# A hybrid recurrent, latent-attention and expert trunk: norm by rows beside the output projection, probabilities as stationary operand, the projection's first unit inside the last heads

## The diff under test

TensorE: the key product is made for two heads at once, with 128 stationary columns instead of 64. The values of a group go to a bank of their own and the key product no longer waits for their copy. In the weighting the transposed probabilities are stationary and the values, with a column of ones beside each head, move with 65 columns; so the result has tokens in rows and its last column is the sum of the probabilities. VectorE divides once for four heads, by a reciprocal of that column, and four transposes turn the four heads' output back. The probabilities of a head are four transposes instead of five; the score matmul of 272 columns becomes two of 144 and 128. The first six of the eight row blocks of the projection's first unit are issued at step 16 (four of them) and step 19 (two).

Behind the projection: no sums of squares by TensorE. For every unit of the projection TensorE turns two row blocks of h into rows and adds their router products, with h as stationary operand and the router's weights scaled by the norm's gain; ScalarE copies the rows and takes their squares with a row sum; VectorE multiplies rows by the gain. The norm's factor per token is applied to the logits and to the rows at the end. The turn of the normed rows by TensorE is gone. The scaling of the probabilities by GpSimd and VectorE is gone.

```diff
+PROB_AT = (0, 160)
+PROB_COLS = 160 + T
...
+        o_rows = [Region(split_at + 4 * (3072 * n + 2560)).sb(f"o_rows{n}", [P, NO, 4 * VH]) for n in range(2)]
...
+        v_sb = probs_r.sb("v_sb", [P, 2, NT, 4, VH + 1])
+        prob = probs_r.sb("prob", [P, 3, PROB_COLS])
+        probT = probs_r.sb("probT", [P, 2, 4 * P])
...
-            return (B[2 * b][:, 0:KEYS_OF_FIRST], B[2 * b + 1][:, 0:T])[t]
+            return (B[b][:, 0:KEYS_OF_FIRST], B[b][:, KEYS_OF_FIRST:KEYS_OF_FIRST + T])[t]
+        def outputs(t):
+            return (B[2], B[7])[t][:, 0:4 * (VH + 1)].rearrange("p (h n) -> p h n", h=4)
...
-            for j in range(HEADS):
-                pool.wait_ge(S("p_inv_ready"), j + 1)
-                b = j % 2
-                r = j % 3
-                pool.tensor_scalar(prob0[:, r, :], prob0[:, r, :], p_inv[:, b, 0:1], None,
-                                   ALU.mult).then_inc(S("prob_ready"), 1)
...
+            def o_hi(g):
+                act.wait_ge(S("o_turned"), g + 1)
+                act.activation(a_hi[:, 2 * g:2 * g + 2, 0:T2], B[3].rearrange("p (k n) -> p k n", k=2),
+                               ACT.Copy).then_inc(S("o_hi_ready"), 1)
...
-            residual_scalar(act, "n3", "ao_added", U_AO, 1, OUT_COLS)
-            norm_std(act, "n3", KD, B[7], T2)
-            for i in range(2 * NO):
-                t, rows = i // 2, OUT_TILES[i // 2][1]
-                act.wait_ge(S("h_rows"), i + 1)
-                act.activation(acc[0:rows, t, HALVES[i % 2]], B[i][0:rows, :], ACT.Copy).then_inc(S("acc_set"), 1)
-            for i in range(2 * NO):
-                act.wait_ge(S("hf_rows"), i + 1)
-                act.activation(hf[:, i // 2, HALVES[i % 2]], B[i], ACT.Copy).then_inc(S("hf_ready"), 1)
+            o_hi(3)
+            def rows_in(q):
+                act.wait_ge(S("h_rows"), q + 1)
+                rows = B[2 + q % 2].rearrange("p (t n) -> p t n", t=NO)
+                act.activation(acc[:, :, 256 * q:256 * (q + 1)], rows, ACT.Copy).then_inc(S("acc_set"), 1)
+                for t in range(NO):
+                    last = act.activation(sq[:, 2 * (q % 2) + t, 0:T2], rows[:, t, :], ACT.Square,
+                                          accum_out=ss_parts[:, t, q:q + 1])
+                last.then_inc(S("rows_squared"), 1)
+            norm_table(act)
+            hi_of(act, U_AO + 2)
+            hi_of(act, U_AO + 3)
+            for q in range(4):
+                rows_in(q)
+            act.wait_ge(S("ss_summed"), 1)
+            act.activation(rs_rows[:, 1, :], rs_rows[:, 0, :], ACT.Sqrt, bias=eps, scale=1.0 / D)\
+                .then_inc(S("std_rows"), 1)
+            act.wait_ge(S("rs_rows"), 1)
+            for t in range(NO):
+                act.wait_ge(S("hf_gain"), 4)
+                act.activation(hf[:, t, :], hf[:, t, :], ACT.Copy, scale=rs_rows[:, 2, t:t + 1])\
+                    .then_inc(S("hf_ready"), 1)
...
+            def evacuate_outputs(g):
+                dve.wait_ge(S("weighted"), 4 * g + 4)
+                for t in range(NO):
+                    last = dve.reciprocal(p_inv[:, t, :], outputs(t)[:, :, VH])
+                link(last)
+                if g >= 2:
+                    dve.wait_ge(S("o_turned"), g - 1)
+                for t in range(NO):
+                    last = dve.tensor_tensor(o_rows[g % 2][:, t, :].rearrange("p (h n) -> p h n", h=4),
+                                             outputs(t)[:, :, 0:VH],
+                                             p_inv[:, t, :].unsqueeze(2).to_broadcast([P, 4, VH]), ALU.mult)
+                last.then_inc(S("o_evacuated"), 1)
+            def o_lo(g):
+                dve.wait_ge(S("o_hi_ready"), g + 1)
+                ks = slice(2 * g, 2 * g + 2)
+                dve.tensor_tensor(a_lo[:, ks, 0:T2], B[3].rearrange("p (k n) -> p k n", k=2),
+                                  a_hi[:, ks, 0:T2].bitcast(F32), ALU.subtract).then_inc(S("o_lo_ready"), 1)
...
+                if s >= 8 and s % 4 == 0:
+                    evacuate_outputs((s - 8) // 4)
                 if s and s < HEADS and s % 4 == 0:
                     evacuate_values(s // 4)
-                if 2 <= s < HEADS + 2:
-                    j, b = s - 2, s % 2
-                    dve.wait_ge(S("exp_done"), j + 1)
-                    if j >= 2:
-                        dve.wait_ge(S("prob_ready"), j - 1)
-                    dve.reciprocal(p_inv[:, b, 0:NO], p_sum[:, b, 0:NO]).then_inc(S("p_inv_ready"), 1)
-                    dve.wait_ge(S("p_inv_ready"), j + 1)
-                    dve.tensor_scalar(prob1[:, j % 3, :], prob1[:, j % 3, :], p_inv[:, b, 1:2], None,
-                                      ALU.mult).then_inc(S("prob1_ready"), 1)
...
+            def rows_gain(q):
+                dve.wait_ge(S("acc_set"), q + 1)
+                cols = slice(256 * q, 256 * (q + 1))
+                dve.tensor_tensor(hf[:, :, cols], acc[:, :, cols],
+                                  g_ffn[:, cols].unsqueeze(1).to_broadcast([P, NO, 256]), ALU.mult)\
+                    .then_inc(S("hf_gain"), 1)
+            def ao_add(q):
+                dve.wait_ge(S("w_used"), U_AO + q + 1)
+                for j in range(2):
+                    k = 2 * q + j
+                    dve.tensor_tensor(h[:, k, OUT_COLS], (B[4 + j] if q % 2 == 0 else B[j])[:, 0:T2], h[:, k, OUT_COLS],
+                                      ALU.add).then_inc(S("ao_added"), 1)
+            ao_add(0)
+            lo_of(dve, U_AO + 2)
+            ao_add(1)
+            dve.wait_ge(S("g_ffn_landed"), 16)
+            rows_gain(0)
+            lo_of(dve, U_AO + 3)
+            ao_add(2)
+            rows_gain(1)
+            ao_add(3)
+            rows_gain(2)
+            dve.wait_ge(S("rows_squared"), 4)
+            dve.tensor_reduce(rs_rows[:, 0, :], ss_parts[:, :, :], AX.X, ALU.add).then_inc(S("ss_summed"), 1)
+            rows_gain(3)
+            dve.wait_ge(S("std_rows"), 1)
+            dve.reciprocal(rs_rows[:, 2, :], rs_rows[:, 1, :]).then_inc(S("rs_rows"), 1)
+            dve.wait_ge(S("rs_rows"), 1)
             dve.wait_ge(S("logits_psum"), 1)
-            link(dve.tensor_copy(logit[:, :, :], B[6][:, 0:16].rearrange("p (t e) -> p t e", t=2)))
+            for t in range(NO):
+                last = dve.tensor_scalar(logit[:, t, :], B[6 + t][:, 0:N_EXPERTS], rs_rows[:, 2, t:t + 1], None,
+                                         ALU.mult)
...
+        def turn_outputs(pe, g):
...
+            for k in range(2):
+                for t in range(NO):
+                    last = pe.transpose(B[3][:, 256 * k + P * t:256 * k + P * (t + 1)],
+                                        o_rows[g % 2][:, t, P * k:P * (k + 1)], ident)
+            last.then_inc(S("o_turned"), 1)
...
+                first, second = scores(b, 0), scores(b, 1)
+                q0, q1 = q_head[0:n, b, 0:P], q_head[0:n, b, P:T2]
+                pe.matmul(first, q0, k_head[0:n, b, 0:KEYS_OF_FIRST], start=True, stop=True)
+                pe.matmul(second[:, 0:T - P], q1, k_head[0:n, b, P:T], start=True, stop=True)
+                pe.matmul(second[:, T - P:T], q1, k_head[0:n, b, 0:P], start=True,
+                          stop=True).then_inc(S("scored"), 1)
...
+            def ao_blocks(q, ks, block_ready=lambda k: None):
+                u = U_AO + q
+                wh, wl = blocks_of(u % 2, 2048, KD)
+                if ks[0] == 0:
+                    pe.wait_ge(S("w_lo_ready"), u + 1)
+                    if q >= 2:
+                        pe.wait_ge(S("ao_added"), 2 * (q - 1))
+                for k in ks:
+                    block_ready(k)
+                    for j, bank in enumerate(ao_banks(q)):
+                        cols = slice(P * j, P * (j + 1))
+                        last = three(pe, bank[:, 0:T2], wh[:, k, cols], wl[:, k, cols], a_hi[:, k, 0:T2],
+                                     a_lo[:, k, 0:T2], k == 0, k == KD - 1)
+                if ks[-1] == KD - 1:
+                    last.then_inc(S("w_used"), 1)
...
-                            o = (B[4][0:rows, 0:256], B[5][0:rows, 0:256], B[4][0:rows, 256:512])[t]
+                            o = (B[3][:, 0:256], B[5][0:16, 256:512], B[3][:, 256:512])[t]
...
-                        pe.wait_ge(S("v_ready"), g + 1)
-                    for k in range(KC):
-                        c0 = hh * (NOPE + VH)
-                        last = three(pe, B[4][0:NOPE, 0:T], kh[:, k, c0:c0 + NOPE], kl[:, k, c0:c0 + NOPE],
-                                     c_hi[:, k, :], c_lo[:, k, :], k == 0, k == KC - 1)
-                    last.then_inc(S("kq_psum"), 1)
+                    if hh % 2 == 0:
+                        c0 = hh * NOPE
+                        for k in range(KC):
+                            last = three(pe, B[4][:, 0:T], kh[:, k, c0:c0 + P], kl[:, k, c0:c0 + P], c_hi[:, k, :],
+                                         c_lo[:, k, :], k == 0, k == KC - 1)
+                        last.then_inc(S("k_psum"), 1)
...
```

(172 more changed lines are left out.)

76 lines of the change are left out of this document (38 added, 38 removed).

## What the kernel has to compute

```
# queries: 256 tokens; keys: 272 positions (16 meta + 256); block-causal mask by chunk of 64
q (64 + 32 rope), k (64 + 32 rope shared), v (64)        # per head, from latents of 384 and 256
s = (q_nope @ k_nope.T + q_pe @ k_pe.T) / sqrt(96)
o = softmax(where(mask, s, -1e30)) @ v                   # 16 heads x 64 = 1024
h = h + o @ w_o                                          # 1024 x 1024
hf = h * rsqrt(mean(h*h) + 1e-6) * norm_ffn[1]
logits = hf @ w_router                                   # 8 experts
top_v, top_i = top_k(logits, 2); gates = softmax(top_v)
h = h + sum_e gate_e * (silu(hf @ w1[e]) * (hf @ w3[e])) @ w2[e]     # 1024 -> 3584 -> 1024
out = rmsnorm(h, norm_final)[16:]
```

## The kernel as it stood

| | us |
|---|---|
| median of 3 runs (lowest, highest) | 1496.08 (1496.02, 1498.72) |
| the profiled execution's own time | 1498.41 |
| span of its profile | 1496.6 |
| TensorE busy | 1441.0 (96%) |
| VectorE busy | 1181.4 (79%) |
| ScalarE busy | 1013.9 (68%) |
| mean granted TensorE clock | 0.98 |

### Its profile

How to read it: one execution, slowest core, us unless ns; L and a number is a source line. 1 busy time by engine, 2 the same in 40 slices (tenths; PEclk the granted TensorE clock), 3 DMA queues, 4 the chain that set the end, 5 groups by cost and what they waited for, 6 DMA issues and landing times.

```text
span 1496.6 us, 21553 instructions
## 1 busy us (share of the span) xinstructions
PE 1441.0 (96%) x7586; PEld 1218.4 (81%) x7586; DVE 1181.4 (79%) x1407; ACT 1013.9 (68%) x1286; POOL 39.9 (3%) x45
## 2 busy tenths in 40 slices
PE   9999999977988999999999999999999999999995
PEld 8899999976658788788888888878888888888884
DVE  7866665476643789888898888888888888888895
ACT  6866664344542777777777777777777777777773
POOL 0000000000110000000000000000000000001000
PEclk9999999988988899999999999999999999999998
DMA  8435556453120799999999999999999999999990
GB/s 275 141 113 169 176 185 208 152 174 115 57 85 14 263 370 356 371 378 366 362 387 371 368 364 371 373 354 374 376 351 381 377 347 383 377 363 366 394 367 30
DMA packets 211817, 426.64 MB, mean 285 GB/s; under 512 B 7985, under 2 KB 63793, under 8 KB 211761
## 3 DMA queue, kind: packets, MB, share of 16 engines
q1 hardware_dynamic: 208704, 415.36, 77.1%
q0 software_dynamic: 2912, 10.49, 1.8%
q10 hardware_dynamic: 144, 0.06, 0.0%
HBM read 420.11 MB, written 5.77 MB: 285 GB/s over the span
## 4 chain that ended last, share of the span: by engine, by line
PE 89%; DVE 4%; ACT 4%; issue 2%; DMA 1%; DVEq 0%; ACTq 0%; POOL 0%; POOLq 0%
PE bank L772 21%; PE bank L774 21%; PE bank L773 21%; PE bank L408 6%; PE bank L409 6%; PE bank L410 6%; PE bank L710 2%; PE bank L470 1%; PE bank L510 1%; PE bank L1839 1%; PE bank L1822 1%; PE bank L1823 1%; ACT m_hi L645 1%; DVE m_lo L651 1%; DMA raw<-in_rnn_w_in 1%
## 5 line engine op out<-in xcount | busy, mean ns | idle before, releaser
L651 DVE TENSOR_TENSOR m_lo<-m_raw,m_hi 128x1024 fp32r<-128x1024 f32 x672 | 790.5, 1221 | 108.0 <-ACT m_hi L645 107.8
L645 ACT ACTIVATE m_hi<-m_raw 128x1024 fp32r<-128x1024 f32 x672 | 674.1, 1053 | 230.4 <-PE bank L774 230.4
L772 PE MATMUL bank<-m_hi,xe_hi 128*128 128x512 f32 x896 | 358.4, 400 | 2.1 <-issue 2.1
L773 PE MATMUL bank<-m_lo,xe_hi 128*128 128x512 f32 x896 | 354.0, 395 | 0.0
L774 PE MATMUL bank<-m_hi,xe_lo 128*128 128x512 f32 x896 | 354.0, 395 | 0.0
L772 PEld LDWEIGHTS bank<-m_hi,xe_hi 128*128 128x128 f32 x896 | 169.2, 189 | 39.8 <-issue 2.2
L774 PEld LDWEIGHTS bank<-m_hi,xe_lo 128*128 128x128 f32 x896 | 169.0, 189 | 39.8
L773 PEld LDWEIGHTS bank<-m_lo,xe_hi 128*128 128x128 f32 x896 | 169.3, 189 | 37.9
L772 PE MATMUL bank<-m_hi,gt_hi 128*128 128x512 f32 x448 | 178.1, 398 | 1.0 <-DVE gt_lo L840 1.0
L774 PE MATMUL bank<-m_hi,gt_lo 128*128 128x512 f32 x448 | 177.1, 395 | 0.0
L773 PE MATMUL bank<-m_lo,gt_hi 128*128 128x512 f32 x448 | 176.8, 395 | 0.0
(11 more groups left out here) (264 smaller groups left out, 1438.2 us busy)
## 6 DMA issues: line engine op xcount, KB each, us to landing
m_raw<-in_moe_w SPq DMA_DIRECT2D x336, 1024.0 KB, 5.9
raw<-in_ffn_w SPq DMA_DIRECT2D x22, 1024.0 KB, 5.1
raw<-in_ffn_w SPq DMA_DIRECT2D x8, 1408.0 KB, 6.1
raw<-in_rnn_w_in SPq DMA_DIRECT2D x7, 1024.0 KB, 9.5
raw<-in_attn_w_out SPq DMA_DIRECT2D x4, 1024.0 KB, 5.0
y_rows<-y_rows POOLq DMA_DIRECT2D x7, 512.0 KB, 6.3
raw<-in_rnn_w_out SPq DMA_DIRECT2D x3, 1024.0 KB, 5.1
raw<-in_q_w_up SPq DMA_DIRECT2D x4, 576.0 KB, 5.5
```

The source lines that it names most:

```text
L645: act.activation(m_hi[:, u % SPLIT, cols], m_raw[:, u % RAW, cols], ACT.Copy).then_inc(S("m_hi_ready"), 1)
L651: dve.tensor_tensor(m_lo[:, u % SPLIT, cols], m_raw[:, u % RAW, cols], m_hi[:, u % SPLIT, cols].bitcast(F32), ALU.subtract).then_inc(S("m_ ...
L772: pe.matmul(o, xh, wh, start=first, stop=False)
L773: pe.matmul(o, xh, wl, start=False, stop=False)
```

## A guess before measuring

The prediction took TensorE at full clock to bound the heads, with a chain of latencies behind them. Savings of 8 + 3 + 2 + 10 = 23 us gave 1473 us, range 1464 to 1482.

## Timing with the edit

New time over old: 0.9906, so faster.

The changed kernel takes 1483.28 us as the median of 4 runs (1482.52 to 1484.25), against 1497.4 us (1496.02 to 1499.05) for the kernel before. The ratio is 0.9906, with a 95% interval of 0.9888 to 0.9923: about 14 us less, where 23 us less were forecast.

What follows compares the result with a forecast made beforehand.

Steps and rivals of the forecast that it cites:

- The heads: Attention heads, bound by TensorE: 0.5 us a head, 8 us in all, plus 3 us from the key product's wait.
- The weighting: In each head: ten records limited by weight loads at about 0.13 us each, 1.3 us instead of about 1.5.
- the halved key product: In the heads: half of the key product goes, about 0.37 us a head.
- the key product's wait for the copy of the values: In the heads: this wait, about 1 us a group, goes, saving 3 us.
- The last heads and the projection: From 427.94 us on: early projection matmuls against a longer end, net gain 1 to 3 us, projection itself even.
- 36 early projection matmuls: In the last heads: they fit TensorE's idle time of some 4 us, and the projection loses 4.3 us.
- The serial end: After the last four heads: the end waits for their division, turn and split, costing 3 us.
- The routing: Behind the projection, 18.1 us: about 6 us plus 2.5 us of hidden routing remain, saving 9 to 10 us.
- The strongest way to slower: In the heads: gaps around 65-column matmuls drop the clock to 0.5, kernel about 1540 us; slower was given 0.03.

## Afterwards

### Why the forecast was 9 us too good

The changed kernel took 1483.28 us, 0.9906 of the kernel before (0.9888 to 0.9923); 1473 us had been forecast, with a range of 1464 to 1482. The direction held. The main cause of the 14 us that were gained is the row norm beside the projection: put alone on the old attention it took 1487.16 us, 11.5 us less than the kernel before, run beside it. The new attention gained 9.7 us by step 15 of the heads, and 5.0 us were lost again before the projection ended: about 3.4 because TensorE ran at half its clock for 20 us instead of 10, and some 1.6 that are lost at equal time at half clock too. With TensorE's waits in those steps filled by matmuls that nothing uses, the clock stayed up and the kernel took 1475.34 us.

**The heads: 11 us forecast, 9.7 measured.** The scores of step 15 start at 417.27 instead of 427.00 us. The weighting was priced at ten records of 0.13 us, 1.3 us, against the old 1.5. No run shows that price: a pair of records takes 0.36 us where the number of rows changes from the pair before, and 0.17 to 0.22 us where it does not and nothing is waited for, so nine of the twelve weightings by step 15 take 1.48 us and three, behind a gap of 0.14 us, take 1.72. That is as much as before, 1.51 and 1.55 us; the 0.2 us a head that was forecast did not come. What paid were the halved key product and the key product's wait for the copy of the values, 1.10 us in each group before and gone after: a group of four heads takes 19.6, 20.3 and 19.6 us instead of 22.7. TensorE stayed the bound, busy for 19.4 of the 19.6 us of a group. The Trainium skill, "TensorE: Matmul & The Clock Gate", section "LDWEIGHTS (loading the stationary operand)", says that a weight load takes its time by columns and not by rows; the trace of the changed kernel agrees: the loads of the weighting take 182 ns with 16 rows and 188 to 192 ns with 128 rows of the same 128 columns. In the kernel before, loads of 64 columns took 130 to 135 ns.

**The last heads and the projection: 2 us gain forecast, 5.0 us loss measured. This is the step that failed.** The forecast let 36 early projection matmuls, 4.3 us, fill idle time of the last four steps, charged 3 us for the last division, turn and split, and took the projection itself as even. These figures give 1.3 us; the 2 us that went into the sum are the middle of a stated 1 to 3 us. The serial end came as forecast: division, turn, copy and split take 0.77, 1.13, 0.61 and 0.70 us one behind the other before the projection goes on. But every piece was priced at the clock of the heads. In the trace the clock is at half from about 427 to 447 us, before the change from 437 to 447 us. That costs about 3.4 us: with only the first wait filled the time at half clock is 10.2 us, as in the kernel before, and the stretch from step 15 to the end of the projection takes 45.0 us, where the changed kernel took 48.4 and the kernel before 43.4. The other 1.6 us are lost at equal time at half clock. Half of them is the projection, which was not even: the row norm put alone on the old attention, again with 10.2 us at half clock, lengthened the stretch to 44.2 us. What lost the remaining 0.8 us was not separated. With all the waits filled the stretch takes 40.9 us, 2.5 us less than before. That looks like the forecast's gain and is none at equal clock: the 43.4 us hold 10.2 us at half clock, which by half of TensorE's busy time from 437 to 447 us, 9.2 us, I estimate at 4.6 us.

The placement of the early matmuls did not fit the idle time either. Twenty-four of them, 2.9 us, stood in front of the weighting of step 16, where TensorE has 0.83 us to wait (seen when the unit was put behind the heads), and none at steps 17 and 18, where it waits 0.69 us each. The same matmuls handed out to those waits gave 1476.43 us, 7 us less, without one instruction more, with 6.8 us at half clock.

**Beginning the first unit early** was worth little as it was placed: with the whole unit put behind the heads again the kernel took 1484.16 us, within the uncertainty of the changed kernel, though the stretch was 2.6 us longer in the trace.

**The routing: 9 to 10 us forecast, 9.5 measured.** From the end of the projection to the first expert product it went from 28.1 to 18.6 us. The scaling, the router behind it and the second turn were gone, and the last unit's copy and squares took their place. That the total hit is in part luck. Up to the point where TensorE starts to place the chosen tokens the forecast left 8.5 us of 18.1, and 6.2 are left (465.63 to 471.82 us). Behind it everything was to stay, but the placing took 1.3 us and the gather 1.15 us longer, 6.59 instead of 5.44 us, with the clock at half from 471.4 to 481 us; with the earlier waits filled the gather took 5.33 us.

**The strongest way to slower**, a fallen clock through all sixteen heads, did not come. From 360 to 420 us the granted clock is 1.00 in each ten microseconds, with narrow weightings in every step. A fallen clock was real, but it acted behind the heads, where the old kernel had shown it already (0.85 and 0.64 from 430 to 450 us); it had been weighed as an accident for the whole and left out of the sum of that stage.

What stays open is what makes a wait count. The old kernel kept its clock through waits of 0.83 us that ended at 429.29 and 433.15 us and lost it at 437 us, behind two more of 0.46 and 0.83 us, while the changed one lost it about 2 us after its first wait of 0.69 us. And longer waits that stood alone in the heads left the clock at 1.00, three of 1.10 us in the kernel before (the last one is shown) and one of 1.12 us in the changed one at 358.51 us:

```profile
408.96 0.34 PE L408 MATMUL bank<-c_hi,w_hi 128*64 128x272 f32 x1 [1.10 <-DVE v_sb L1527]
```

With 65-column matmuls in the waits the clock also held, so the width of the filling does not decide it; whether the narrow work around the waits does was not tried.

### What to carry to other kernels

Price work in a stage of short dependent steps at the clock that the trace shows there, and ask of each wait that stays whether it will move the clock's fall. Independent work is worth most inside the waits, in portions of their size: the same 36 matmuls gave 7 us more when two portions of six went to waits of 0.69 us. Compare a stretch with its predecessor at equal time at half clock before its gain or loss is put down to the clock. And read a change's parts apart: a large total can come from one of them alone while another gives back its own gain.

### What the runs showed of the hardware

In the changed kernel one wait of 0.69 us in otherwise dense work, at 424.2 us, was followed by a fall of the granted clock from 1.00 to 0.50 about 2 us later; filling that wait alone moved the fall 3 us on, behind the next such wait. The length of a wait does not decide it by itself: single waits of 1.10 us in the heads of the kernel before, and one of 1.12 us in the changed kernel, were followed by no fall. In the changed kernel the clock returned only at 447 us, although TensorE was without pause from 441.9 us and had been dense from 429 to 438 us at the lower level. The Trainium skill, "TensorE: Matmul & The Clock Gate", section "A second HAM failure mode: psum-queue depth-cycling", describes TensorE idling briefly between groups of matmuls, often enough that the clock goes back and forth between its two levels; the trace agrees in that the clock fell and rose again more than once (1.00 to 0.50 at 426.8 us, back at 447.2, down again near 471.4, back near 481) with no pause of TensorE longer than 1.41 us from 420 us to the first return.

Useless work made the kernel faster: 34 added wide matmuls took it from 1483.28 to 1475.34 us, and 18 narrow ones to 1474.32 us.
